# Sums of state-space rows in a second mixer's output projection: from VectorE to GpSimd

## What was changed

`sum_y` for groups 1 and 2 goes from VectorE's queue to GpSimd's, with the same four operations. On GpSimd, group 1 follows the gain of the fourth piece and a wait for VectorE's `sum_y(0)`; group 2 follows the gain of the eighth. VectorE keeps `sum_y(0)` and all of `sum_out`.

```diff
@@ VectorE
                     if (s, q) == (37, 3):
                         sum_out(0)
-                    if (s, q) == (38, 2):
-                        sum_y(1)
                     if q == 1 and Z0 + 1 <= s <= NP:
...
-                sum_y(2)
                 sum_out(1)
                 sum_out(2)
@@ GpSimd
+                def sum_y(gi):
+                    if gi:
+                        pool.wait_ge(gained, 4 * gi)
+                    g, ys = OUT_GROUPS[gi], y_sum[gi]
+                    a11, a12, a21, a22 = (y_block(g, i, h) for i in range(TT) for h in range(2))
+                    step(pool.tensor_tensor(ys[:, 0], a21, a22, ALU.add))
+                    step(pool.tensor_tensor(ys[:, 2], a11, a21, ALU.subtract))
+                    step(pool.tensor_tensor(ys[:, 1], ys[:, 0], a11, ALU.subtract))
+                    pool.tensor_tensor(ys[:, 3], a12, ys[:, 1], ALU.subtract).then_inc(y_summed, 1)
...
                         ins.then_inc(gained, 1)
+                        if j == KT // 2 - 1:
+                            pool.wait_ge(y_summed, 1)
+                            sum_y(1)
+                        if j == KT - 1:
+                            sum_y(2)
```

## What the kernel has to compute

```python
def hybrid_mixer_2(h, w_in, ..., w_out, rel_table):
    z, xbc, dt_raw, q, k, v = jnp.split(h @ w_in, HY_SPLITS, axis=-1)
    ...
    y = y.reshape(b_, s, SSM_D_INNER).astype(h.dtype)
    y = rms_norm(y * jax.nn.silu(z), ssm_norm_g)          # 2048 wide
    att = dilated_attention(q, k, v, rel_table)           # 1024 wide
    return jnp.concatenate([y, att], axis=-1) @ w_out     # 3072 -> 1024
```

## Baseline

| quantity | before |
|---|---|
| median of 3 runs | 1472.97 us |
| lowest, highest | 1471.86, 1478.15 us |
| profiled execution, its own time | 1474.04 us |
| its span | 1472.3 us |
| TensorE (PE) busy | 1382.5 us, 94% |
| VectorE (DVE) busy | 811.6 us, 55% |
| GpSimd (POOL) busy | 259.0 us, 18% |
| ScalarE (ACT) busy | 248.1 us, 17% |

### Its profile

One profiled execution on the slowest core, in us unless ns is written; L12 is line 12 of the kernel. 1 busy time (PEld: TensorE's weight loads), 2 busy tenths in 40 slices (PEclk: granted clock), 3 DMA queues, 4 the chain that ended last, 5 costly groups with the idle time before them and its releaser, 6 DMA issues. The chain is left out here.

```text
span 1472.3 us, 18919 instructions
## 1 busy us (share of the span) xinstructions
PE 1382.5 (94%) x7561; PEld 1018.4 (69%) x7561; DVE 811.6 (55%) x1405; ACT 248.1 (17%) x530; POOL 259.0 (18%) x342
## 2 busy tenths in 40 slices
PE   5999999988757999999999999999999999999997
PEld 1877655644333888778888888777776868777774
DVE  2458785332223677853544674888744963544432
ACT  2221211000001211322435101000002032000001
POOL 5078010000001100543436304000021000000000
PEclk9999999998888999999999999999999999999999
DMA  9976788899999588846773456988853633545530
GB/s 345 324 253 230 273 341 328 366 415 416 417 418 369 184 299 290 298 142 157 182 174 117 143 171 201 333 323 326 311 183 103 215 94 115 168 151 168 166 120 29
DMA packets 176055, 355.57 MB, mean 242 GB/s; under 512 B 7289, under 2 KB 137040, under 8 KB 158560
## 3 DMA queue, kind: packets, MB, share of 16 engines
q1 hardware_dynamic: 166720, 313.64, 59.8%
q0 software_dynamic: 9248, 40.71, 9.5%
HBM read 352.58 MB, written 1.74 MB: 241 GB/s over the span
## 5 line engine op out<-in xcount | busy, mean ns | idle before, releaser
L1823 PE MATMUL PS<-HT,ring 128*128 128x256 f32 x1152 | 258.3, 382 | 0.1
L1823 PEld LDWEIGHTS PS<-HT,ring 128*128 128x128 f32 x1152 | 215.5, 190 | 36.0 <-issue 7.9
L2724 PE MATMUL PS<-ring,hid 128*128 128x512 f32 x320 | 143.5, 592 | 0.0
L2724 PEld LDWEIGHTS PS<-ring,hid 128*128 128x128 f32 x320 | 60.8, 190 | 60.3 <-issue 58.4
L2718 PE MATMUL PS<-HT,ring 128*128 128x256 f32 x464 | 101.6, 379 | 0.0
L2718 PEld LDWEIGHTS PS<-HT,ring 128*128 128x128 f32 x464 | 87.8, 190 | 11.8
L1264 PE MATMUL PS<-ring_extra,slot_rows 128*32 128x256 f32 x576 | 54.6, 431 | 27.7 <-DMA ring_extra<-in_expert_w_gate 7.9
L1541 DVE TENSOR_TENSOR X<-X,PS 128x1024 f32<-128x1024 f32 x14 | 17.1, 1221 | 111.6 <-PE PS L1317 111.6
L2747 PE MATMUL PS<-ring,half_sums 128*128 128x256 f32 x288 | 68.1, 379 | 0.0
L2747 PE MATMUL PS<-ada_stage,half_sums 128*128 128x256 f32 x288 | 68.1, 379 | 0.0
L2747 PE MATMUL PS<-ring,HT 128*128 128x256 f32 x288 | 65.2, 379 | 0.0
(11 more groups left out here) (653 smaller groups left out, 2283.4 us busy)
## 6 DMA issues: line engine op xcount, KB each, us to landing
ring<-in_hy_w_in SPq DMA_DIRECT2D x40, 1024.0 KB, 7.5
ring_extra<-in_w_ada SPq DMA_DIRECT2D x24, 1024.0 KB, 8.5
ada_stage<-in_ada_w POOLq DMA_DIRECT2D x24, 1024.0 KB, 7.6
ring<-in_ffn_w_gate SPq DMA_DIRECT2D x22, 1024.0 KB, 5.7
ring<-in_ffn_w_up SPq DMA_DIRECT2D x22, 1024.0 KB, 5.9
ring<-in_ffn_w_down SPq DMA_DIRECT2D x22, 1024.0 KB, 5.1
ring_extra<-in_expert_w_down SPq DMA_DIRECT2D x18, 1024.0 KB, 22.9
ring_extra<-in_expert_w_up SPq DMA_DIRECT2D x18, 1024.0 KB, 20.1
```

Source lines behind the costliest of these rows:

```text
L1823: mm = pe.matmul(dst, w[:, k, half * P:(half + 1) * P], HT[:, k, :], start=(k == 0), stop=(k == KT - 1))
L2724: mm = pe.matmul(PS[:, 4 + 2 * i + h, :], hid[:, par, f, i * P:(i + 1) * P], w[:, f, h * 512:(h + 1) * 512], start=first and f == 0, stop= ...
```

## On the chip

The edit hardly moved the run time (+0.39%).

| quantity | before | after |
|---|---|---|
| median of 8 runs each | 1475.74 us | 1482.26 us |
| lowest, highest | 1471.86, 1478.15 us | 1478.12, 1484.13 us |
| profiled execution, its span | 1472.3 us | 1476.4 us |
| TensorE busy | 1382.5 us | 1383.7 us |
| VectorE busy | 811.6 us | 811.9 us |

The changed kernel takes 1.0039 times as long, with a 95% interval of 1.0024 to 1.0053. That is 5.8 us more (3.5 to 7.8) on the kernel before, whose median over these 8 runs is 1475.74 us, above the 1472.97 us of its first three. The two medians of the table lie 6.5 us apart, which is inside that interval.

The account below looks back on a forecast made before the run. TensorE was taken to bound the kernel; no gain from VectorE and a likeliest stop of about 2.5 us, on the 1472.97 us measured until then, gave 1475.5 us, with a range of 1471.5 to 1481.0 us.

Parts of the forecast that it names:

- TensorE is the limit: Around the projection's start, 831 to 838 us, TensorE is busy in all 7.00 us and stays the limit until the projection ends.
- freeing VectorE brings nothing: VectorE's two times four sums of about 0.7 us hide behind TensorE, so giving them up was expected to bring no gain.
- the third set decides: The projection's second part waits for all three sets of row sums before its first product, at 838.24 us.
- the engines take turns: Each of GpSimd's four sums waits for one VectorE weight sum of 1.23 us; the set takes about 10 us, ending at 840.7.
- the time at which the eighth piece is ready: GpSimd was taken to finish the gain of the eighth piece at 830.7 us, before its four sums.
- another 1 us: The slowed first moved set pushes pieces five to seven back, which can delay the eighth by this much.
- the range given for it: The row sums needed by the projection's second part were expected to arrive between 836 and 842 us.
- the stop: TensorE stands still before the projection's second part for 0 to 4 us, likeliest about 2.5 us; nothing later gives it back.

## Review

### Why the prediction had the right direction and less than half the size

The prediction was 1475.5 us, 2.5 us above the 1472.97 us measured until then, and most likely within half a per cent; the measured change is a factor of 1.0039, 5.8 us (3.5 to 7.8). The range given reached from 1471.5 to 1481.0 us; the measured 1482.26 us lies above it.

The main cause of the measured outcome: VectorE, freed of the third set of row sums, starts its weight sums 6.7 us earlier against the start of the projection, and there they run beside GpSimd's work on the same rows. The two engines hold each other up, the third set (`sum_y(2)`) is ready 17.0 us after the start of the projection in place of 8.2, and TensorE, which wants it after 12.9 us and sets the time, stands still for 4.1 us and then works 2.4 us longer, since its clock comes back at half. With one wait added to the changed kernel, which lets VectorE begin its weight sums only after GpSimd's last row sum, the row sums came after 10.7 us, TensorE did not stop and the time was that of the kernel before (ratio 1.000, 0.9988 to 1.0012).

- That TensorE is the limit and that freeing VectorE brings nothing was right: outside the stop and the slow products after it, the projection takes as long as before, and VectorE idled 9.25 us in the kernel with the wait at no cost.
- That the third set decides, by a wait for all sets ahead of the second part, was right: with that set alone back on VectorE the ratio was 0.999 (0.9979 to 1.0001), with the second set (`sum_y(1)`) alone back 1.0038 (1.0022 to 1.0054).
- That the engines take turns, each of GpSimd's four sums waiting for one weight sum, was right in kind and too dear: 10 us were given for the four, and they took 7.4 (from 832.73 to 840.16). A pair took 2.2 us in place of 2.5, and the weight sums ran out before the fourth. In quiet the four take 5.3.
- The first step that failed is the time at which the eighth piece is ready. The prediction kept it at 830.7 us as before, with at most "another 1 us" for the second set's place in GpSimd's queue. The piece was ready 4.1 us later than before (9.45 against 5.33 us after the start of the projection). Of this, 1.1 us is a later start, of the size given; it takes the second set and the weight sums together, since with either one out of the way the piece was taken up as early as before. The other 3.1 us were put at nothing: the piece's own three operations, the addition of the squares and the two gains, took 6.1 us in place of 3.1, because the weight sums already ran beside them and not only beside the four row sums. They could start as soon as the row sums no longer stood ahead of them, and that could be read off the diff. The set was thus ready just beyond the range given for it (17.0 us after the start of the projection, where 10.7 to 16.7 were given), and the stop came to 4.1 us where 2.5 was called likeliest and 4 the most. That it came this near is in part luck: the price of the four sums was 2.6 us too high, and with their real 7.4 us the same working would have given a stop of 0.9 us at most.
- The second step that failed is that the sum had no term for the clock. After the stop of 4.1 us the granted clock was 0.50, and the second part of the projection took 26.66 us in place of 24.25. When products of a constant matrix filled most of the gap, the clock stayed at 1.00 and the part took 24.24. These 2.4 us are over a third of the 6.6 us lost in the projection.
- The level was also off: the kernel before has a median of 1475.74 us over eight runs, and the forecast was built on 1472.97 of three. Counted from 1475.74, the same range would have ended at 1483.8 us and held the result; the change of 5.8 us would still be over twice the 2.5 us forecast.

The Trainium skill's page "SBUF — State Buffer", section "Who interferes with whom", says that a VectorE instruction with two inputs in SBUF contends with a GpSimd instruction that reads SBUF. The same page of the Trainium skill, section "SBUF: two separate sides", says that whichever of the two starts first has the shared ports for the whole instruction while the other blocks fully. The changed kernel's trace agrees in the main: 2.13 and 2.17 us beside each other against 1.27 and 1.23 alone, and 1.27 for GpSimd's last sum while VectorE's operations had one input in PSUM. A pair took 2.2 us, though, where 1.27 and 1.23 add up to 2.50.

The Trainium skill's page "GPSIMD Engine Reference", section "Key points", puts VectorE at about twice GpSimd's speed for elementwise work; here it is 0.69 against 1.27 us, a factor of 1.8.

What stays open: the kernel with most of the gap filled did not become faster as a whole (1.005, 1.0036 to 1.0064). In its profiled execution 4.8 us were lost behind the projection, about 2.0 of them around a wait for VectorE, held up by GpSimd once more, and 1.4 in each of two later stretches at a lower clock. Why they fall there, and how much of them belongs to every run, is not known.

### What to carry to other kernels

When work moves from one engine to another, ask what the relieved engine will do in that time: it does not idle, it starts its next work earlier, and if that work and the moved work get in each other's way, price both as running side by side from the moment the queue is free. A wait on the relieved engine can be worth more than its freedom, when it has slack and the other engine has the deadline; here it gave back what the move had cost, and no more. A stop of the limiting engine is priced with the clock it comes back at, not only with its length.

### What the runs showed of the hardware

- VectorE and GpSimd operations with both inputs in SBUF took turns in the main: a pair took 2.2 us (833.31 to 835.52), where 1.23 and 1.27 alone add up to 2.50.
- The turns are not always even: one VectorE operation of 2.35 us took 9.94 us beside four GpSimd operations in a row (7.51 us), though its record starts at 1079.57 us and that of the first of the four at 1079.84.
- In its stop of 4.08 us TensorE's granted clock fell from 1.00 to 0.50, and the first products after it ran at half clock; the 2.41 us so lost were over half as much as the stop itself. After a stop of 2.54 us the clock was 0.50 as well, and 1.68 us were lost.
- The same wait does not always end in the same clock: behind one of 1.95 us in TensorE's work after the projection the clock was 0.50 in the kernel with the filled gap, and 1.00 in the changed kernel.
